# Reordering the routing step ahead of the experts: logits per tile, choice before gates, gather and three weight splits before the branch

### What is the reference?

```python
x = x + merged @ w_out[l]
h = _rmsnorm(x, norm_ffn[l])
x = x + _moe_ffn(h, router[l // 2], moe_w1[l // 2], moe_w3[l // 2], moe_w2[l // 2])
...
def _moe_ffn(h, router, w1, w3, w2):
    xt = h.reshape(T, D)
    logits = (xt @ router).astype(jnp.float32)
    top_logit, top_idx = lax.top_k(logits, TOP_K)      # 2 of 8 experts
    gates = jax.nn.softmax(top_logit, axis=-1)
    ...                                                # SwiGLU of the chosen experts, rows sorted by expert
    out = jax.ops.segment_sum(y_s * weight_s[:, None].astype(y_s.dtype), token_s, num_segments=T)
```

### What was edited?

The logits of tile 0 are computed between the last quarter of the projection and the turn of tile 1, into another PSUM bank. VectorE makes the choice first, then the difference of the best logits, the slots, the first selection and the flag, and only then the gates. The first gather stands before the branch on TensorE; only its last part, which needs the gates, waits for them. ScalarE splits the first three weight units before the branch instead of behind it. On VectorE the order behind the branch was selection, split 0, take, split 1; it becomes split 0, split 1, take. One memset goes.

```diff
@@ -578,7 +578,7 @@
         hidden_hi, hidden_lo = sem("hidden_hi"), sem("hidden_lo")
         out_tile = sem("out_tile")
         RT_P = Steps(sem("router_products"), "logits", "slots")
-        RT_V = Steps(sem("router_vector"), "gap", "chosen", "flag")
+        RT_V = Steps(sem("router_vector"), "chosen", "gap", "flag", "gates")
 
 
         moe_selected, moe_gathered, moe_taken = sem("moe_selected"), sem("moe_gathered"), sem("moe_taken")
@@ -1028,7 +1028,7 @@
 
                         act.wait_ge(glu_done, (e + first) * FT + (t if t >= 2 else 1))
                         f(glu[:, t % 2, :], banks[:, 4 + t % 4, 0:T], ACT.Silu).then_inc(glu_silu, 1)
-                act.sem_inc(unit_hi, NE * PART_UNITS)
+                act.sem_inc(unit_hi, NE * PART_UNITS - 3)
 
             def moe_split(g):
 
@@ -1077,8 +1077,6 @@
                 f(result_parts[0], bank(4, 2), ACT.Copy, scale=small[:, 176 + e % 2:177 + e % 2]).then_inc(moe_result_hi, 1)
 
             def experts_short():
-                for g in range(3):
-                    moe_split(g)
                 moe_inputs(0)
                 moe_turned_selection(0)
                 moe_split(3)
@@ -1260,6 +1258,8 @@
                 else:
                     act.wait_ge(RT_V.sem, RT_V.at("gap"))
                     run(f(small[:, 4:6], small[:, 6:8], ACT.Exp), RT_A, "exp")
+                    for g in range(3):
+                        moe_split(g)
                     act.wait_ge(RT_V.sem, RT_V.at("flag"))
                     with act.If(act.value_load(crowded[0:1, 0:1], min_val=0, max_val=1) == 0):
                         experts_short()
@@ -1677,6 +1677,16 @@
                                    parts_of(g, 512 * (k % 4), 512), k == 0, k == KT - 1)
                 return ins
 
+            def router_logits(a):
+
+                pe.wait_ge(hT_first, a + 1)
+                pe.wait_ge(hT_second, a + 1)
+                for k in range(KT):
+                    ins = mm(bank(4)[:, a * NE:a * NE + NE], hT[:, k, a * P:a * P + P],
+                             par("router", k * NE, NE), k == 0, k == KT - 1)
+                if a:
+                    RT_P.mark(ins, "logits")
+
             def project(r, part_ready):
 
                 def unit_of(c, i):
@@ -1690,6 +1700,8 @@
                 quarter(1, 0, range(KT), unit_of).then_inc(proj_full, 1)
                 norm_turn(2 * r + 1, 0)
                 quarter(1, 1, range(KT), unit_of).then_inc(unit_used, NPROJ)
+                if r == 1:
+                    router_logits(0)
                 norm_turn(2 * r + 1, 1)
 
             def project_halves(r):
@@ -1811,6 +1823,8 @@
                 ins.then_inc(moe_gathered, 1)
                 if e >= 2:
                     pe.wait_ge(moe_result_lo, e - 1)
+                elif e == 0:
+                    pe.wait_ge(RT_V.sem, RT_V.at("gates"))
                 for a in range(TT):
                     pe.transpose(bank(4)[:, a * P:a * P + P], sel[:, a, :], const("ident"))
                 for a in range(TT):
@@ -1838,7 +1852,6 @@
                 ins.then_inc(moe_turned, 1)
 
             def experts_short():
-                moe_gather(0)
                 for e in range(NE):
                     pe.wait_ge(moe_input_lo, e + 1)
                     for j in range(IN_SLABS):
@@ -2068,14 +2081,7 @@
                 if l == 0:
                     ffn_split("dense", 1)
                 else:
-                    pe.wait_ge(hT_first, TT)
-                    pe.wait_ge(hT_second, TT)
-                    for a in range(TT):
-                        for k in range(KT):
-                            ins = mm(bank(0)[:, a * NE:a * NE + NE], hT[:, k, a * P:a * P + P],
-                                     par("router", k * NE, NE), k == 0, k == KT - 1)
-                    RT_P.mark(ins, "logits")
-
+                    router_logits(1)
                     pe.wait_ge(RT_V.sem, RT_V.at("chosen"))
                     for a in range(TT):
                         mm(bank(1)[:, a * NE:a * NE + NE], const("strict"), chosen[:, a, 0:NE], True, a == 0)
@@ -2084,6 +2090,7 @@
                     for a in range(TT):
                         ins = mm(bank(1)[:, 2 * NE:3 * NE], const("ones"), chosen[:, a, 0:NE], a == 0, a == 1)
                     RT_P.mark(ins, "slots")
+                    moe_gather(0)
                     pe.wait_ge(RT_V.sem, RT_V.at("flag"))
                     with pe.If(pe.value_load(crowded[0:1, 0:1], min_val=0, max_val=1) == 0):
                         experts_short()
@@ -2568,36 +2575,38 @@
                 lg = small[:, 64:64 + TT * NE].rearrange("p (a e) -> p a e", a=TT)
                 top = small[:, 96:96 + TT * 8].rearrange("p (a e) -> p a e", a=TT)
                 idx = small[:, 128:128 + TT * 8].rearrange("p (a e) -> p a e", a=TT)
-                run(dve.tensor_copy(lg, bank(0)[:, 0:TT * NE].rearrange("p (a e) -> p a e", a=TT)))
+                run(dve.tensor_copy(lg, bank(4)[:, 0:TT * NE].rearrange("p (a e) -> p a e", a=TT)))
                 for a in range(TT):
                     run(dve.max(top[:, a, :], lg[:, a, :]))
 
                     run(dve.max_index(top_index[:, a, :], top[:, a, :], lg[:, a, :]))
                 run(dve.tensor_copy(idx, top_index[:, :, :]))
+                for a in range(TT):
+                    tmp = small[:, 160 + NE * a:160 + NE * a + NE]
+                    run(ts(tmp, const("experts"), idx[:, a, 0:1], None, ALU.is_equal))
+                    ins = stt(chosen[:, a, 0:NE], const("experts"), idx[:, a, 1:2], tmp, ALU.is_equal, ADD)
+                    if a:
+                        run(ins, RT_V, "chosen")
+                    else:
+                        run(ins)
                 run(tt(small[:, 6:8], top[:, :, 1], top[:, :, 0], SUB), RT_V, "gap")
+                dve.wait_ge(RT_P.sem, RT_P.at("slots"))
+                run(dve.tensor_copy(slot[:, :, 0:NE], grid(bank(1)[:, 0:2 * NE], 2)))
+                moe_select(0)
+                run(dve.tensor_reduce(small[:, 12:13], bank(1)[:, 2 * NE:3 * NE], AX, MAX))
+                run(ts(crowded[:, :], small[:, 12:13], float(CAP), None, ALU.is_gt), RT_V, "flag")
                 dve.wait_ge(RT_A.sem, RT_A.at("exp"))
 
                 run(ts(small[:, 8:10], small[:, 4:6], 1.0, None, ADD))
                 run(dve.reciprocal(small[:, 8:10], small[:, 8:10]))
                 run(tt(small[:, 10:12], small[:, 8:10], small[:, 4:6], MUL))
-                run(dve.memset(w(WORK - 96, 96), 0.0))
                 for a in range(TT):
                     tmp = small[:, 160:160 + NE]
                     run(ts(router_gates[:, a, :], const("experts"), idx[:, a, 0:1], small[:, 8 + a:9 + a],
                            ALU.is_equal, MUL))
                     run(ts(tmp, const("experts"), idx[:, a, 1:2], small[:, 10 + a:11 + a], ALU.is_equal, MUL))
                     run(tt(router_gates[:, a, :], router_gates[:, a, :], tmp, ADD))
-                    run(ts(tmp, const("experts"), idx[:, a, 0:1], None, ALU.is_equal))
-                    ins = stt(chosen[:, a, 0:NE], const("experts"), idx[:, a, 1:2], tmp, ALU.is_equal, ADD)
-                    if a:
-                        run(ins, RT_V, "chosen")
-                    else:
-                        run(ins)
-                run(dve.tensor_copy(gate_of[:, :, 0:NE], router_gates[:, :, :]))
-                dve.wait_ge(RT_P.sem, RT_P.at("slots"))
-                run(dve.tensor_copy(slot[:, :, 0:NE], grid(bank(1)[:, 0:2 * NE], 2)))
-                run(dve.tensor_reduce(small[:, 12:13], bank(1)[:, 2 * NE:3 * NE], AX, MAX))
-                run(ts(crowded[:, :], small[:, 12:13], float(CAP), None, ALU.is_gt), RT_V, "flag")
+                run(dve.tensor_copy(gate_of[:, :, 0:NE], router_gates[:, :, :]), RT_V, "gates")
 
             def moe_select(e):
 
@@ -2665,10 +2674,9 @@
                 tt(x[:, r, :], x[:, r, :], bank(6, 2), ADD).then_inc(moe_added, 1)
 
             def experts_short():
-                moe_select(0)
                 moe_split(0)
+                moe_split(1)
                 moe_take(0)
-                moe_split(1)
                 moe_inputs(0)
                 moe_select(1)
                 moe_split(2)
```

### What did one profiled run look like?

How to read it: one execution, slowest core, us unless ns; L and a number is a source line. 1 busy time by engine, 2 the same in 40 slices (tenths; PEclk the granted TensorE clock), 3 DMA queues, 4 the chain that set the end, 5 groups by cost and what they waited for, 6 DMA issues and landing times.

```text
span 1988.5 us, 32234 instructions
## 1 busy us (share of the span) xinstructions
PE 1868.5 (94%) x13950; PEld 1665.7 (84%) x13950; DVE 1315.3 (66%) x1380; ACT 1010.2 (51%) x1195; POOL 263.0 (13%) x152
## 2 busy tenths in 40 slices
PE   7998999999999999699999999787999897889999
PEld 7988888999898898688888888684989795669998
DVE  5988765544598776488888998655544465945443
ACT  5672345433567234467667776545433345655331
POOL 0021002433002100000000000000525000004342
PEclk9999999999999999799999999898999998789999
DMA  6422345554333235288888988343554343015552
GB/s 262 145 107 86 128 177 204 180 192 162 116 136 107 97 127 190 97 304 323 322 324 326 346 335 322 143 175 141 181 197 149 117 170 127 1 64 212 180 191 74
DMA packets 50977, 359.89 MB, mean 181 GB/s; under 512 B 5776, under 2 KB 5904, under 8 KB 8464
## 3 DMA queue, kind: packets, MB, share of 16 engines
q1 hardware_dynamic: 50832, 357.79, 48.8%
HBM read 356.72 MB, written 1.05 MB: 180 GB/s over the span
## 4 chain that ended last, share of the span: by engine, by line
PE 56%; DVE 6%; ACT 2%; issue 1%; DMA 0%; DVEq 0%; ACTq 0%
PE banks L1281 56%; DVE ring_lo L2124 1%; DVE work L2783 1%; DVE work L2864 1%; DVE small L2868 1%; ACT work L765 1%; PE banks L1837 0%; DVE h_lo L2174 0%; ACT high L765 0%; ACT h_hi L765 0%; ACT scr L765 0%; PE banks L2017 0%; DVE more_lo L2124 0%; DVE work L2476 0%; ACT L765 0%
## 5 line engine op out<-in xcount | busy, mean ns | idle before, releaser
L1281 PE MATMUL banks<-h_hi,ring_lo 128*128 128x256 f32 x1664 | 471.2, 283 | 0.0
L1281 PE MATMUL banks<-h_hi,high 128*128 128x256 f32 x1520 | 439.0, 289 | 4.1 <-DVE h_lo L2174 3.3
L1281 PE MATMUL banks<-h_lo,high 128*128 128x256 f32 x1520 | 430.6, 283 | 0.0
L2124 DVE TENSOR_TENSOR ring_lo<-ring,high 128x2048 fp32r<-128x2048 f32 x154 | 352.7, 2300 | 90.8 <-ACT high L765 89.3
L734 POOL CAST g_hi<-hidden 128x256 fp32r<-128x256 f32 x66 | 151.9, 2302 | 1371.9 <-DVE hidden L2142 1371.9
L765 ACT ACTIVATE high<-ring 128x2048 fp32r<-128x2048 f32 x154 | 292.2, 1902 | 67.7 <-DMA ring<-weights_in 60.9
L1281 PEld LDWEIGHTS banks<-h_hi,ring_lo 128*128 128x128 f32 x1664 | 319.0, 192 | 0.0
L1281 PEld LDWEIGHTS banks<-h_hi,high 128*128 128x128 f32 x1520 | 291.9, 192 | 9.5 <-issue 5.3
L1281 PEld LDWEIGHTS banks<-h_lo,high 128*128 128x128 f32 x1520 | 292.0, 192 | 2.6 <-issue 2.4
L765 ACT ACTIVATE work<-banks 128x512 f32<-128x512 f32 (+5 forms) x133 | 85.6, 649 | 287.3 <-PE banks L1281 276.6
L2124 DVE TENSOR_TENSOR more_lo<-more,more_high 128x2048 fp32r<-128x2048 f32 (+1 forms) x86 | 189.6, 2218 | 38.0 <-ACT more_high L765 38.0
(11 more groups left out here) (273 smaller groups left out, 3739.9 us busy)
## 6 DMA issues: line engine op xcount, KB each, us to landing
ring<-weights_in SPq DMA_DIRECT2D x225, 1024.0 KB, 4.9
more<-weights_in SPq DMA_DIRECT2D x104, 1024.0 KB, 4.9
more<-weights_in SPq DMA_DIRECT2D x8, 512.0 KB, 4.3
ring<-weights_in SPq DMA_DIRECT2D x6, 512.0 KB, 4.9
consts<-consts_in SPq DMA_DIRECT2D x1, 2033.0 KB, 17.3
params<-params_in SPq DMA_DIRECT2D x1, 1162.5 KB, 10.9
x<-x_in SPq DMA_DIRECT2D x2, 512.0 KB, 3.8
out<-x SPq DMA_DIRECT2D x4, 256.0 KB, 2.0
```

The lines of the kernel that those rows point to most:

```text
L1281: return pe.matmul(out_, lhsT, rhs, start=start, stop=stop, **kw)
L2124: tt(lo_of(g), ring_of(g), hi_of(g).bitcast(F32), SUB).then_inc(unit_lo, 1)
```

### How long did it take before?

| | before |
|---|---|
| median of 3 runs | 1990.87 us |
| the profiled execution's own time | 1990.26 us |
| its span in the trace | 1988.5 us |
| TensorE busy | 1868.5 us (94%) |
| VectorE busy | 1315.3 us (66%) |
| ScalarE busy | 1010.2 us (51%) |
| turn of the first tile, 16 records, at 801.44 | 1.95 us |
| last product of the projection | 808.54 to 808.94 us |
| granted TensorE clock, 790 to 807 / 807 to 815 / 815 to 822 us | 1.00 / 0.79 / 0.72 |
| granted TensorE clock, 822 to 828 / 828 to 836 / 836 to 846 us | 0.50 / 0.55 / 0.83 |
| each of the 4 vector operations that make the choice | 0.23 us, one every 0.27 us |
| the flag is written; first selection starts | 830.17; 831.23 us |
| TensorE busy, 846 to 860 / 860 to 1200 us (experts) | 14.00 of 14 / 339.96 of 340 us |

### What happened to the run time?

The edit hardly moved the run time (-0.28%).

The changed kernel takes 1983.53 us (median of 16 runs, 1980.67 to 1988.65), the kernel before 1989.91 us beside it (16 runs, 1986.39 to 1991.81). The ratio is 0.9972 with a 95% interval of 0.9964 to 0.9979, which is 4.2 to 7.2 us less. The predicted time was 1985.0 us.

What follows compares the result with a forecast made beforehand. The prediction took the 33 us hand-over before the experts, where TensorE waits, as what the change shortens: 2.65 + 3.0 + 1.35 - 1.95 = 5.05 us, plus 0.8 for the clock; 1990.9 - 5.9 = 1985.0 us, range 1981.5 to 1988.5.

Steps and rivals of the forecast that it cites:

- That this stretch reaches the end: Between the projection's last product and the first expert product, 33 us: time saved there should reach the kernel's end.
- The logits, 2.65 us less: Behind the second turn: half of the 5.30 us of logits moves into TensorE's 2.39 us wait, 2.65 us less.
- Choice first, 3.0 us less: From indices to slot products: the 4.16 us chain shrinks to the choice alone, 1.1 us, so 3.0 us less.
- Selection and gather ahead of the branch, 1.35 us less: From slot products to gather: 2.36 us becomes about 1.0, only slot copy and selection left, 1.35 us less.
- Given back before the take, 1.95 us: From gather's start to expert: VectorE's list delays the take to 8.4 us, expert at 12.0 instead of 10.07, 1.95 us more.
- The clock, 0.8 us of help: At second turn and logits: work in TensorE's gap may hold the clock up, up to 3 us, counted as 0.8.
- its way to slower: Before the expert: longer idle keeps TensorE's clock low, VectorE falls behind first units; about 1995 us, chance of slower 0.03.

### Why the prediction held, and what in it did not

**The main cause.** The kernel became 6.4 us faster because the hand-over between the projection and the experts became shorter: from the projection's last product to the first expert product it took 33.01 us before and 26.95 us after, and the engines' busy times are the same. Two things shortened it. Half of the router's logits moved into a gap in which TensorE idled; with that as the only change the kernel took 1987.6 us against 1989.83 us, 2.2 us less. And VectorE makes the gates and splits weights while TensorE gathers, instead of waiting for it: its waits of 1.26 us for ScalarE and 1.95 us for the gather are gone, so that from the indices of the chosen experts to the take (the scaling of the gathered rows) it took 14.28 us before and 12.58 us after, with a 2.2 us weight split more in that stretch, and from the take to the expert 4.62 and 3.62 us. With all of the change but the early logits the kernel took 1985.01 us against 1989.93. Not all of these 4.9 us come from the new order: in that kernel tile 0's logits also ran while tile 1 was still being copied, which by its trace saves 1.48 us of waiting.

**That this stretch reaches the end: right.** The forecast was that the experts keep TensorE busy behind it. The 4.81 us gained at the first activation product are 4.87 us at the second expert's first activation product (901.88 before, 895.76 after, less the 1.25 us that the execution was ahead), 5.76 us at the last addition of the experts (1270.94 and 1263.93) and 6.75 us at the end of the span.

**The logits, 2.65 us less: right for the half that moved, 3.38 us with the clock.** 32 records took 5.30 us before, the 16 that are left behind the turn took 1.92: 2.65 us moved away, and the rest ran 0.73 us faster, at a granted clock of 0.99. The forecast read the 5.30 us as near half clock, and so the moved half as 1.3 us at full clock. That reading was wrong: the granted clock of that stretch was a mean of 0.67, and the early half took 1.85 us at 1.00; where a run had the clock at 0.50 throughout, 16 records took 3.55 us. The early half did fit into the 2.39 us gap.

**Choice first, 3.0 us less: right as a distance, wrong as a part.** From the indices to the slot products it fell from 4.16 to 1.12 us. But with the gates put back before the choice, and the rest of the change kept, the gather started 3.03 us later and the expert only 0.96 us later. What choice-first takes off ahead of the selection it puts back, as 2.5 us of gates, between the flag and the take, on the engine that the take waits for. TensorE's wait ahead of the expert was shorter too, 3.10 us instead of 5.33, and its first 24 products took 6.33 us instead of 9.12, so the first activation product came 1.83 us earlier. The kernel took 1983.16 us, no longer than the whole change; how much of that the clock brought is not shown by the total.

**Selection and gather ahead of the branch, 1.35 us less: right as a distance.** From the slot products to the gather it took 2.36 us before and 0.97 after, 1.39 less. In the changed kernel the gather is done 2.28 us before the take begins, so these 1.39 us by themselves reach nothing there (an estimate from the timeline). No run moved TensorE's gather alone back behind the branch.

**Given back before the take, 1.95 us: right, 1.74 measured.** The take stood 8.19 us behind the gather's start (8.4 forecast), the gather's own part was done at 5.91 (5.4 forecast). With the take and the low part put before the second split the distance from gather to expert fell from 11.81 to 9.59 us, and the kernel took 1978.29 us. So 2.2 us, beside the 6.06 that the change gained, hung on the place of one split.

**The clock, 0.8 us of help: it came in the logits, but the sum had no term for its cost at the expert.** The forecast hoped that work in TensorE's gap keeps the clock up in the turn and the logits. The turn took 3.67 us before and 3.68 after; the logits behind it ran 0.73 us faster. That the early work did this is not shown: of two other kernels with the same early logits one had turn and logits in 2.05 and 2.15 us, the other in 2.92 and 3.55. At the expert the clock took back 1.25 us: TensorE had idled 5.33 us ahead of it instead of 4.09, and the same 24 products took 9.12 instead of 7.87 us. With twelve extra products in that wait the start was the same (26.89 us), the 24 products took 6.32 us, the first activation product came 2.86 us earlier and the kernel took 1980.13 us. So the idle time does cause the low clock behind it; the 1.25 us are less sure, as a second kernel with 4.09 us of idle time took 8.58 us for the 24 products. The forecast had named this cost as the first half of its way to slower, which was to end at about 1995 us, and had left it out of the sum. The other half, that VectorE falls behind the first units, did not come: TensorE was busy in all of the 9.12 us.

The page "TensorE: Matmul & The Clock Gate" of the Trainium skill, section "What's actually happening", says that the array runs at 1.2 or 2.4 GHz, set by how busy it has been. In these traces products of 512 columns stood 0.43 us apart in a stretch with a granted clock of 0.51 and 0.23 us apart at 1.00, which agrees with the two levels, and with the wait filled the clock was at the upper one from the start. It was not in step with the wait's length alone: 5.33 us of idle time left a mean of 0.66, 5.65 us left 0.69.

**The sum.** To the expert's start it is 3.38 + 3.04 + 1.39 - 1.74 = 6.07 us (6.06 between the two positions); the forecast had 5.05 us, and 5.85 with the 0.8 us for the clock. Less the 1.25 us at the expert that is 4.81 us. The medians' 6.4 us are 1.6 us above that, so it is partly luck that the forecast's total came so near: the cost it left out was made up behind the stretch that it had priced. Single executions spread over 5 to 8 us, and the clock moved the turn and the logits by 3.0 us between two traces, so this rest can't be assigned.

### What carries over to other kernels?

Where several engines hand work round a loop, price a reordering by both paths that meet at the next wait: work moved off the road to one step stands on the road to the next, and a part that saves 3 us by distance can leave the total as it was (here the choice before the gates). Behind such a stretch look at what ran last on each engine before the shared wait: the cheapest gain left here was to move one 2.3 us split from before the take to behind it, which brought 2.2 us to the expert's start. And when TensorE's wait ahead of a dense stretch grows, count what the clock takes behind it; here a shorter wait, or throwaway products in it, gave 2.1 to 2.8 us of that back in the traces. Before calling a run the undoing of one part, look in its trace for waits that went with it: here putting the logits back left out a wait of 1.3 us that the kernel before had.

### What did the runs show of the hardware?

- **Idle time ahead and the clock behind.** With 2.59, 3.10 and 3.10 us of idle time directly ahead of the expert, the granted clock from its first product on was 1.00; with 4.09 us in two traces it was 0.78 and 0.71 in the mean up to the first activation product, with 5.33 and 5.37 us 0.66 and with 5.65 us 0.69. The stretch took 6.32 and 6.33 us at the best (6.99 where VectorE was late with the activation product), then 7.87 and 8.58, 9.12 and 9.08, and 8.82 us. The idle time is not all that counts: of the two traces with 4.09 us, the faster had the gather ahead of it in 5.41 us at a granted clock of 0.69, the slower in 6.77 us at 0.54.
- **The clock's fall is not tied to a place in the program.** The second turn, with 0.70 us of idle time ahead of it, took 2.05 us in one trace, 2.92 in another and 3.6 to 3.7 us in four; the 16 records of logits behind it 2.15, 3.55 and 1.92 us in the same order. Kernels with the same instructions up to there differed so, which may account for part of the spread between executions.
- **A branch is more than its instruction.** From the last operation on VectorE before the branch to the first one behind it, it took 1.04 to 1.05 us in every kernel, and nothing that it needed came later than the flag, which it had written itself. The Trainium skill's page "Advanced Engine Details and Errata", section "Control Flow Timing", gives a compare-and-branch about 108 ns. That no run here shows by itself: the stretch here also holds the load of the flag and the steps around it, and the trace doesn't divide it.
